# Two look-ups move ahead of a work list, and three bias products ahead of the point where the engines meet

**Profiler page.** The page is one execution under the profiler, slowest core; times in us unless marked ns, Lnnn a source line. Parts: engine busy times, 40 slices in busy tenths (PEclk is TensorE's granted clock), DMA queues, the critical chain, the costliest instruction groups (busy, mean ns, idle before and its releaser), DMA issues.

```text
span 1542.5 us, 34091 instructions
## 1 busy us (share of the span) xinstructions
PE 1405.6 (91%) x12913; PEld 745.6 (48%) x12914; DVE 713.4 (46%) x1751; ACT 576.9 (37%) x1096; POOL 332.2 (22%) x222
## 2 busy tenths in 40 slices
PE   6999899899995989999999999999889898999992
PEld 4888676666774334333443443334334333334331
DVE  7999977787215523322232332233223322323237
ACT  4544435655224224322242333333333333223333
POOL 2778786412651000000000000000000000000000
PEclk9999999999998999999999999999999999999996
DMA  4222221111339499999999999999999999999996
GB/s 171 96 95 82 95 82 69 41 42 42 130 131 387 147 363 426 429 428 401 373 409 423 429 429 423 428 427 428 427 428 415 427 415 426 428 392 404 428 420 269
DMA packets 51523, 474.49 MB, mean 308 GB/s; under 512 B 9120, under 2 KB 9504, under 8 KB 26912
## 3 DMA queue, kind: packets, MB, share of 16 engines
q1 hardware_dynamic: 41280, 453.09, 71.1%
q0 software_dynamic: 8480, 16.79, 2.9%
q10 hardware_dynamic: 1728, 4.14, 0.7%
HBM read 470.84 MB, written 16.78 MB: 316 GB/s over the span
## 4 chain that ended last, share of the span: by engine, by line
PE 46%; DMA 19%; issue 1%; DVE 1%; ACT 1%; DVEq 0%; SPq 0%; POOLq 0%; ACTq 0%
PE bank L1091 28%; DMA big<-in_d_w 17%; PE bank L1117 13%; PE bank L1075 1%; PE bank L1103 1%; PE bank L1084 1%; DMA y_rows<-mix,sidx 1%; PE bank L174 0%; PE bank L1067 0%; ACT mix L1049 0%; DMA xT<-y_rows 0%; DVE xT L1364 0%; DVE uT L1358 0%; ACT xT L1056 0%; PE bank L1097 0%
## 5 line engine op out<-in xcount | busy, mean ns | idle before, releaser
L1091 PE MATMUL bank<-big,ring 128*32 128x512 f32 x4992 | 572.4, 605 | 46.2 <-DMA big<-in_d_w 26.9
L1091 PEld LDWEIGHTS bank<-big,ring 128*32 128x32 f32 x4992 | 153.1, 111 | 387.8 <-issue 347.6
L1117 PE MATMUL bank<-big,mix 128*32 128x256 f32 x4992 | 287.3, 381 | 4.4 <-DMA big<-in_d_w 4.3
L1117 PEld LDWEIGHTS bank<-big,mix 128*32 128x32 f32 x4992 | 163.7, 110 | 98.8 <-DMA big<-in_d_w 7.8
L1049 ACT ACTIVATE mix<-bank,sgate 32x256 f32<-32x256 f32 x384 | 178.8, 466 | 66.4 <-PE bank L1117 42.7
L1037 ACT ACTIVATE ring<-ring 128x256 f32<-128x256 f32 x96 | 40.0, 416 | 320.9 <-DVE ring L1257 320.9
L984 POOL DMA_INDIRECT ring<-u_rows,gidx x34 | 34.4, 1011 | 578.5 <-PE bank L1084 565.7
L1034 ACT ACT_TABLE_LOAD x32 | 41.1, 1283 | 253.8 <-PE bank L1075 253.8
L499 PE MATMUL bank<-mix_r,sm_r 128*128 128x512 f32 x304 | 122.1, 402 | 7.4 <-POOL ring_r L238 7.4
L499 PE MATMUL bank<-mix_r,ring_r 128*128 128x512 f32 x320 | 124.9, 390 | 0.0
L499 PE MATMUL bank<-uT_r,sm_r 128*128 128x512 f32 x304 | 118.6, 390 | 0.0
(11 more groups left out here) (284 smaller groups left out, 1710.7 us busy)
## 6 DMA issues: line engine op xcount, KB each, us to landing
big<-in_d_w SPq DMA_DIRECT2D x192, 2048.0 KB, 19.0
ring<-in_d_dense SPq DMA_DIRECT2D x66, 512.0 KB, 3.2
big<-y_rows SPq DMA_DIRECT2D x2, 2048.0 KB, 20.5
xT<-in_d_xT SPq DMA_DIRECT2D x4, 512.0 KB, 5.9
uT<-in_d_x SPq DMA_DIRECT2D x1, 2048.0 KB, 9.6
u_rows<-xT ACTq DMA_DIRECT2D x4, 512.0 KB, 10.5
xT<-y_rows SPq DMA_DIRECT2D x1, 2048.0 KB, 13.8
xT<-y_rows SPq DMA_DIRECT2D x4, 512.0 KB, 5.5
```

Source lines behind the costliest of these rows:

```text
L1091: mm = pe.matmul(halves(bank[g][c * G:(c + 1) * G, :], FC), t.xe[:, k, PLACE[g]:PLACE[g] + G], cols, start=(k == 0), stop=(k == KB - 1), t ...
L1117: mm = pe.matmul(bank[PY[g % 2]][c * G:(c + 1) * G, 0:FC], t.aT[:, g, x, b * G:(b + 1) * G], t.w2[:, b, x, c * FC:(c + 1) * FC], start=(b ...
```

**Timings so far.**

- time, median of 3: 1544.01 us (1543.83 to 1544.32)
- time of the profiled execution: 1544.37 us
- its span: 1542.5 us
- TensorE (PE) busy: 1405.6 us, 91%
- VectorE (DVE) busy: 713.4 us, 46%
- ScalarE (ACT) busy: 576.9 us, 37%
- HBM traffic over the span: 316 GB/s
- last VectorE instruction of the dense half ends: 498.86 us
- first product of piece 0 starts: 514.21 us

**Task.**

```
logits = t @ w_router + b_router
top_val, top_idx = lax.top_k(logits, TOP_K)          # 4 of 32
gate = jax.nn.softmax(top_val, axis=-1)
...
h = xb @ w_mlp1[e] + b_mlp1[e]                       # 1024 -> 2048
glu, lin = jnp.split(h, 2, axis=-1)
a = glu * jax.nn.sigmoid(1.702 * glu) * (lin + 1)    # both clamped at 7
return a @ w_mlp2[e] + b_mlp2[e]
...
out.at[row_tok].add(ys * row_gate[:, None])
```

**Patch.** The gated bias products 0 to 2 are issued by TensorE at the end of the dense half instead of in the second block. The bias products use banks 0, 1 and 2 in turn instead of 0, 1 and 6. Piece 1's expert is taken to be expert 1 and its offset 0 (both constants), so that its `find` and `dispatch` no longer read the list; they stand behind piece 0's `slots` and ahead of the list's arithmetic. TensorE issues bias products 3 to 7 behind `dispatch(1)` and ahead of the list. ScalarE turns its half of piece 0's rows (`turn(0)`) after all eight copies, and VectorE's `turn(0)` now comes directly after the number of pieces is read, ahead of `slots(1)`.

```diff
--- before.py
+++ after.py
@@ -166,7 +166,7 @@
 
 def bias_part(x):
 
-    return x % TT, x // TT, (0, 1, 6)[x % 3]
+    return x % TT, x // TT, x % 3
 
 
 def gated_bias(pe, t, x):
@@ -700,6 +700,11 @@
             pe.wait_ge(t.s_gate, 1)
             pe.transpose(bank[5][:, P:2 * P], t.gate[:, :, :].rearrange("p a n -> p (a n)"), ident).then_inc(t.s_route, 1)
 
+            pe.wait_ge(t.s_late, 48)
+            pe.wait_ge(t.s_gT, TT)
+            for x in range(3):
+                gated_bias(pe, t, x)
+
         @block.vector
         def _(dve):
             step = Chain(dve, t.s_dve)
@@ -938,8 +943,6 @@
 
     with nc.Block() as block:
 
-        first = 0
-
         def expert_of(eng, i):
             return eng.value_load(t.lists[0:1, bass.ds(i, 1)], min_val=0, max_val=E - 1)
 
@@ -1019,10 +1022,9 @@
                 act.activation(t.xe[:, 0:4, :], halves(bank[PX[0]][:, 0:4 * CAP], CAP), ACT.Copy).then_inc(t.s_xe, 1)
 
             for x in range(2 * TT):
-                if x == 6:
-                    turn(0)
                 act.wait_ge(t.s_bias, x + 1)
                 act.activation(t.kept[x], bank[bias_part(x)[2]][:, :], ACT.Copy).then_inc(t.s_kept, 1)
+            turn(0)
             act.wait_ge(t.s_acc, 2)
             act.wait_ge(t.s_lists, 1)
             n = piece_count(act)
@@ -1061,7 +1063,7 @@
         def _(pe):
             def dispatch(i):
 
-                e = expert_of(pe, i) if i is not first else 0
+                e = i if isinstance(i, int) else expert_of(pe, i)
                 pe.wait_ge(t.s_hot, i + 1)
                 for j in range(TT):
                     mm = pe.matmul(bank[5][0:CAP, 32:39], t.hot[:, j, :], t.bring[:, j, bass.ds(e, 1), 0:7].rearrange("p a n -> p (a n)"),
@@ -1164,18 +1166,12 @@
                 else:
                     after(t.s_y)
 
-            dispatch(first)
-
-            pe.wait_ge(t.s_gT, TT)
-            pe.wait_ge(t.s_late, 48)
-            def biases(xs):
-
-                for x in xs:
-                    if x >= 3:
-                        pe.wait_ge(t.s_kept, x - 2)
-                    gated_bias(pe, t, x)
-
-            biases(range(6))
+            dispatch(0)
+            pe.wait_ge(t.s_slots, 2)
+            dispatch(1)
+            for x in range(3, 2 * TT):
+                pe.wait_ge(t.s_kept, x - 2)
+                gated_bias(pe, t, x)
 
             pe.wait_ge(t.s_list, 1)
             for c in range(LIST):
@@ -1183,14 +1179,11 @@
             mm.then_inc(t.s_listrow, 1)
 
             pe.wait_ge(t.s_diag, 1)
-            pe.matmul(bank[2][:, 0:P], t.kf[:, K_ONE:K_ONE + P], t.diag[:, :], start=True, stop=True).then_inc(t.s_first, 1)
+            pe.matmul(bank[6][:, 0:P], t.kf[:, K_ONE:K_ONE + P], t.diag[:, :], start=True, stop=True).then_inc(t.s_first, 1)
 
             turn(0)
-            biases(range(6, 2 * TT))
             pe.wait_ge(t.s_lists, 1)
             n = piece_count(pe)
-            pe.wait_ge(t.s_slots, 2)
-            dispatch(1)
             pe.wait_ge(t.s_kept, 2 * TT)
             pe.wait_ge(t.s_efirst, 1)
             with pe.Fori(0, n) as i:
@@ -1211,9 +1204,9 @@
 
             def find(i, chain, base):
 
-                e = expert_of(dve, i) if i is not first else 0
+                e = i if isinstance(i, int) else expert_of(dve, i)
                 for j in range(TT):
-                    ins = dve.tensor_scalar(t.hot[:, j, :], t.kb[:, B_SLOT:B_SLOT + HOT], t.first[:, bass.ds(i, 1)] if i is not first else 0.0,
+                    ins = dve.tensor_scalar(t.hot[:, j, :], t.kb[:, B_SLOT:B_SLOT + HOT], 0.0 if isinstance(i, int) else t.first[:, bass.ds(i, 1)],
                                             t.place[:, j, bass.ds(e, 1)], ALU.add, ALU.is_equal)
                     if j < TT - 1:
                         chain.add(ins)
@@ -1270,8 +1263,10 @@
             dve.memset(t.gidx[CAP:P, :], int(SKIPPED)).then_inc(t.s_blank, 1)
             pre = Chain(dve, t.s_pre)
             dve.sem_inc(t.s_slots, 1)
-            find(first, pre, 0)
-            pick(first)
+            find(0, pre, 0)
+            pick(0)
+            slots(0, pre, 0)
+            find(1, pre, 0)
             work = Chain(dve, t.s_work)
             dve.wait_ge(t.s_route, 4)
             work.link(dve.tensor_copy(t.cnt[:, :], bank[7][:, 0:E]))
@@ -1279,7 +1274,6 @@
             for m in range(2, -(-SEQ // CAP)):
                 work.link(dve.scalar_tensor_tensor(t.more[:, :], t.cnt[:, :], float(CAP * m), t.more[:, :], ALU.is_gt, ALU.add))
             work.link(dve.tensor_tensor_scan(t.run[:, :], t.kf[:, K_ONE:K_ONE + E], t.more[:, :], 0.0, ALU.mult, ALU.add))
-            slots(first, pre, 0)
             extra, own, before, isx = (t.tmp[:, c:c + 1] for c in range(4))
             pnum = t.kf[:, K_P:K_P + 1]
             work.link(dve.tensor_scalar(extra, pnum, float(E), None, ALU.subtract))
@@ -1313,11 +1307,10 @@
             dve.wait_ge(t.s_listrow, 1)
             dve.tensor_copy(t.lists[:, :], bank[7][0:1, 0:LIST * P]).then_inc(t.s_lists, 1)
             dve.wait_ge(t.s_first, 1)
-            dve.tensor_copy(t.first[:, :], bank[2][:, 0:P]).then_inc(t.s_efirst, 1)
+            dve.tensor_copy(t.first[:, :], bank[6][:, 0:P]).then_inc(t.s_efirst, 1)
             dve.wait_ge(t.s_efirst, 1)
             dve.wait_ge(t.s_lists, 1)
             n = piece_count(dve)
-            find(1, pre, 0)
             turn(0)
             slots(1, pre, 0)
             for x in (6, 7, 0, 1, 2, 3, 4, 5):
```

**After the run.** New time over old: 1.0017, so close to no change.

| | before | after |
|---|---|---|
| median of 20 runs each, us | 1544.12 | 1546.68 |
| ratio, 95% interval | | 1.0017 (1.0011 to 1.0022) |
| in us | | +2.6 (+1.7 to +3.4) |

The change made the kernel slower by 0.17%: small, but clear of noise.

A forecast was written before the change was run, and what follows sets the result against it. Time was taken as set between the dense half's end and piece 0's first product, a shift reaching the end about one for one; 2.2 + 1.2 - 1.9 - 0.4 = +1.1 us gave 1545.1 us, between 1542.6 and 1547.6.

The forecast's parts named there:

- the meeting waits for the early products: End of the dense half: six early bias passes outlast TensorE's gap, so the engines' meeting comes about 2.2 us later.
- the second look-up ahead of the list, on VectorE: Before the list: the second look-up, with the wait for the first dispatch product, costs VectorE about 1.2 us.
- the list and the pieces without the look-up between them: Behind the lists: without the second look-up, part of the idle before it and its dispatch product, about 1.9 us saved.
- TensorE has fewer bias products to finish before the list: Before the list: TensorE has fewer biases left to finish, which brings back about 0.4 us.
- strongest way to a slower end: TensorE, waiting for the second look-up, falls to half clock; ten passes hold up the list: some 4 us later, 1548.0 us.
- the shift of the first product reaches the end one for one: From piece 0's first product, at 514.21 us, to the end: a shift there should reach the end about one for one.

**Why the forecast was right, and which term failed.**

The main cause of the slowdown: three bias products, six passes, were put into a gap of TensorE ahead of the meeting of the engines, in which it has half clock and in which they do not fit. They take 4.78 us and end 2.56 us after VectorE is done, so the second block begins 2.33 us later. Moving these three products alone, with the new banks and everything else as before, made the kernel 3.5 us slower (1.9 to 5.2); the change without these three, so with the look-up of piece 1 (`find` and `dispatch`) moved and the new banks kept, left the first product of piece 0 where it was (18.85 us from the last copy of the gates, in both) and the time within its noise (+0.9 us, -0.5 to +2.3).

The forecast was 1545.1 us, 1.1 us above before; measured were 1546.7 us, +2.6 us (1.7 to 3.4), inside the range, and within 0.2% as forecast. The mechanism at the meeting was foreseen. Of the four terms three came out within 0.25 us and the fourth with the wrong sign, 1.75 us off; that the sum still fell inside the range is owed to the width of the range. Term by term:

| term of the sum, us | forecast | trace |
|---|---|---|
| the meeting waits for the early products | +2.2 | +2.33 |
| the second look-up ahead of the list, on VectorE | +1.2 | +0.98 |
| the list and the pieces without the look-up between them | -1.9 | -1.95 |
| TensorE has fewer bias products to finish before the list | -0.4 | +1.35 |
| sum | +1.1 | +2.71 |

- The meeting. Forecast and measured agree, because the passes were priced at half clock, as the trace before showed it (0.86 us a pass), not at full clock (0.43 us). Six passes at full clock would have ended about 0.3 us after VectorE (496.6 + 6 x 0.43 = 499.2 in the trace before, against 498.86).
- The second look-up on VectorE. The list's last column is written 8.58 us behind the meeting after the change and 7.60 us behind it before: +0.98 us. With the three products alone moved it stayed at 7.60 us.
- Behind the list. The look-up and its dispatch product are gone from there, with the last two bias products: 4.37 us instead of 6.32 us from the list product to the first product of piece 0.
- The failed term. It was taken that TensorE, with fewer bias products before the list, would take the list up about 0.4 us sooner. The reverse happened: TensorE now stands 1.80 us for the second look-up, has fallen to half clock by then (0.56 in the window from 503 to 504 us, 0.50 in the next), and does the ten passes behind it in 7.25 us, of which only the last ones run at full clock. The list, which VectorE finishes at 509.72 us, is taken up at 511.65 us, 1.93 us later; before, that gap was 0.58 us (507.31 to 507.89), which makes +1.35 us. The forecast had named this fall of the clock as its strongest way to a slower end, but outside the sum and at some 4 us above the kernel before; it cost less, since VectorE needs 8.58 us for the list in any case. With the wait moved behind the ten passes, and nothing else changed, they started 2.26 us sooner behind the meeting and took 4.54 us at full clock, the list product waited for VectorE again, and the stretch from the meeting to the first product shrank by 1.77 us in the trace; the measured time did not show it (+2.5 us, 1.1 to 3.9, against +2.6). So the term misses that wait, and not the effect it names: in the two kernels that have the three products early and no such wait, this one and the one with the three products alone moved, the gap between the list's last column and the list product was 0.11 and 0.12 us, 0.47 and 0.46 us less than before. In the two that have the wait it was 1.93 us, in the change, and 1.90 us, with nine more bias products ahead of the meeting.
- That the shift of the first product reaches the end one for one, as forecast. The pair of profiled executions alone would not show it: they lie 0.83 us apart, since the execution before stood longer ahead of piece 1 (5.71 against 5.29 us) and then took longer for 32 products (6.30 against 5.05 us). That is hardly a gain of the change: the kernel with the look-up alone moved stood only 4.40 us there and was no faster. Two things show the one for one. From the first product to the end of the span the profiled execution before takes 1028.3 us (1542.5 - 514.21), that after 1027.3, and the four others 1027.2, 1026.3, 1027.3 and, with the first product 10.70 us later on the clock of the span, 1027.3 us. And the times follow the shift, above all where it is made large:

| kernel | first product later than before, us | time above before, us |
|---|---|---|
| look-up moved alone | 0.00 | +0.9 (-0.5 to +2.3) |
| wait for the look-up behind the ten passes | +1.63 | +2.5 (+1.1 to +3.9) |
| the change | +2.71 | +2.6 (+1.7 to +3.4) |
| three bias products moved alone | +3.01 | +3.5 (+1.9 to +5.2) |
| nine more bias products ahead of the meeting | +11.27 | +11.4 (+8.6 to +14.2) |

Each distance is counted from the last copy of the gates in one execution; each time is the median of 4 to 20, against the kernel before timed beside it. The large shift rules out a slack that takes up half of it; the small ones agree within their intervals. The Trainium skill, page "TensorE: Matmul & The Clock Gate", section 'Part 1: The HAM clock gate (the "warmup" mystery)', says that the throttled state is the default and activity releases the throttle. The trace of the change agrees: the granted clock is 0.50 where the early products begin, behind a stretch in which TensorE mostly waited, 1.00 when they end, and 0.50 again behind the two waits for the look-ups.

What stays open: what TensorE waits for ahead of piece 1 (4.34 to 5.71 us in the six traces, released by nothing that the profile shows), how the lateness of the ten passes divides between their late start and the half clock, which no run took apart, and whether leaving the bias products behind the meeting and the second dispatch product behind them together would gain anything; that was not tried.

**What to carry to other kernels.**

Work is free in an engine's gap only if it fits at the clock that the engine has in that gap: read the granted clock of the window, take the price of a pass at that level, and compare the end with the engine that now arrives last. Work taken out of a stretch that it kept busy can have a price too: the same ten passes took 7.25 us behind two short waits (7.24 us in a second kernel with both waits), and 4.54 us without the second; with the three products alone moved, the passes behind one wait also kept full clock (six in 2.82 us). And where what lies behind a point takes the same time however late it starts, as here (1026.3 to 1028.3 us), a shift of that point is the change of the time; a kernel that enlarges the shift shows that better than a pair of profiles.

**What was not expected of the hardware.**

The clock came back at different times for the same work. The six early passes met full clock during the fifth of them in the traces of the change and of the three products alone (4.78 and 4.81 us for six), but not before all six were through in the trace with the second dispatch product moved back (5.46 us), though that part of the program is the same. With nine more products ahead of the meeting it came in the seventh pass.

The mean clock of the window in which it came back is 0.65 (499 to 500 us) in the change, 0.94 (500 to 501) with the three products alone, 0.93 (502 to 503) with the dispatch product moved back and 0.62 (501 to 502) with the nine more. An estimate from these means puts the return about 4.0 us after the first early pass began in the change and with the three products alone, and 5.6 and 5.7 us after it in the other two. With the nine more products, 18 more passes thus cost 8.56 us instead of the 7.7 us that full clock would have given. In the two late cases the clock had also fallen sooner ahead of the gap: from 491 to 492 us it is 0.95 and 0.76 there, and still 1.00 in the other two. Whether the one goes with the other was not tested. These are one execution each; how far the return of the clock moves from run to run was not measured.
